# Sample rounds of a sparse-attention step: plain transposes for the probabilities, scores and compressed keys on smaller TensorE tiles

## The edit

Six edits in the sample stage. (1) `turn` uses plain transposes of the exponentials; `values` sums selected, window and compressed branches in three columns of the bank, and `copy_own` scales and adds them in three VectorE steps; the diagonal matrix goes, and a turn waits for two exponentials (the third turn for all four). The tile of new tokens is turned in one piece and multiplied by two value tiles, padded with zeros, one for each branch. (2) Selected scores use 64-row halves of TensorE: the second four pages are stored with their halves swapped, queries are laid in both halves, and the two banks' matmuls alternate; window and new scores use 64 rows too. (3) The second layer of the compressed keys runs on two column tiles of 64. (4) Compressed scores run on four column tiles of 32. (5) The prompt's compressed scores put the keys on the stationary side, 4 matmuls of 512 columns; ScalarE copies the bank and 4 transposes turn it. (6) GpSimd lays out 8 query blocks where it laid 4.

```diff
-    for pg in range(NPAGE):
-        which = page_id(sp, I, M, b, pg, "pages_sel")
-        sp.dma_start(S[:, pg], I["pages_sel"][bass.ds(which, 1)]...)
+    for pg in range(NPAGE):
+        pages = I["pages_sel"][pg // (NPAGE // 2)]
+        which = page_id(sp, I, M, b, pg, pages)
+        sp.dma_start(S[:, pg], pages[bass.ds(which, 1)]...)
...
-            dst = QB[half, s, j, at:at + HPG * STEPS].rearrange("p (h t) -> p h t", h=HPG)
-            nc.gpsimd.tensor_copy(dst, QS[half, j, :, bass.ds(b * STEPS, STEPS)]).then_inc(done, 1)
+            for x in range(halves):
+                place = (par + x) % 2
+                dst = QB[place * HD:(place + 1) * HD, s, j, at:at + HPG * STEPS].rearrange("p (h t) -> p h t", h=HPG)
+                nc.gpsimd.tensor_copy(dst, QS[half, j, :, bass.ds(b * STEPS, STEPS)]).then_inc(done, 1)
...  compress
-                for j in range(2):
-                    at = CKB[:, j * NB:(j + 1) * NB]
-                    pe.matmul(at, W2[:, 0, HD:3 * HD], HIDB[:, 0, 2 * j * NB:(2 * j + 1) * NB], start=True, stop=False)
-                    last = pe.matmul(at, W2[:, 0, 0:2 * HD], HIDB[:, 0, (2 * j + 1) * NB:(2 * j + 2) * NB], start=False,
-                                     stop=True)
+                keys = HIDB[:, 0, :].rearrange("p (j r c) -> p r j c", j=2, r=2)
+                for r in range(2):
+                    at = CKB[r * HD:(r + 1) * HD, :].rearrange("p (j c) -> p j c", j=2)
+                    last = pe.matmul(at, W2[:, 0, HD:2 * HD], keys[:, r], start=True, stop=True)
...  compressed_scores
-                for j in range(2):
-                    last = pe.matmul(ps[3][:, CSC], QBN[:, b % 2, j, :], CKT[:, j, :], start=(j == 0), stop=(j == 1))
+                for g in range(NKV):
+                    r = slice(g * GQ, (g + 1) * GQ)
+                    last = pe.matmul(ps[3][r, CSC], QBN[:, b % 2, g // 2, r], CKT[:, g // 2, :], start=True, stop=True)
...  scores
+                def group(at, g, swapped, keys):
+                    r, half = slice(g * GQ, (g + 1) * GQ), (g + swapped) % 2
+                    h = slice(half * HD, (half + 1) * HD)
+                    return pe.matmul(at[r, :], QBR[h, s, g // 2, r], keys(h, g // 2), start=True, stop=True)
...
-                for bank in range(2):
-                    groups(ps[bank][:, :], lambda j: SEL[s][:, 4 * bank:4 * bank + 4, j * PAGE:(j + 1) * PAGE]).then_inc(score, 1)
+                for g in range(NKV):
+                    for bank in range(2):
+                        last = group(ps[bank][:, :], g, bank,
+                                     lambda h, j: SEL[s][h, 4 * bank:4 * bank + 4, j * PAGE:(j + 1) * PAGE])
+                        if g == NKV - 1:
+                            last.then_inc(score, 1)
...  turn
-                if q == 0:
-                    pe.wait_ge(scaled, b + 1)
+                if q % 2 == 0:
+                    pe.wait_ge(expd, 4 * b + 2 + q)
...
-                        last = pe.matmul(turns[:, cols], PR[b % 2][:, at:at + w], DG[:, br, :], start=True, stop=True)
+                    last = pe.transpose(turns[:, m * P:(m + 1) * P], PR[b % 2][:, at:at + P], ident)
...  values
-                        last = pe.matmul(ps[3][r, SUM], PT[0:k, t, r], v[:, g * HD:(g + 1) * HD], start=(t == 0), stop=(t == 13))
+                for n, tiles in enumerate((selected, window, [(13, slice(0, NCS), CV[0:NCS, s, :])])):
+                    for m, (t, k, v) in enumerate(tiles):
+                        for g in range(NKV):
+                            r = slice(g * GQ, (g + 1) * GQ)
+                            last = pe.matmul(ps[3][r, SUMS[n]], PT[k, t, r], v[:, g * HD:(g + 1) * HD], start=(n + m == 0),
+                                             stop=(m == len(tiles) - 1), skip_group_check=True)
...  prompt_scores
-                        for h in range(HPG):
-                            last = pe.matmul(rows[:, t, j, :, h, :], QN[:, j, h, t * P:(t + 1) * P], CKD[:, j],
-                                             start=True, stop=True)
+                        at = 32 * (2 * t + j)
+                        last = pe.matmul(ps[5][at:at + 32, :].rearrange("p (h q) -> p h q", h=HPG),
+                                         CKD[:, j].rearrange("p r c -> p (r c)"), QN[:, j, :, t * P:(t + 1) * P],
+                                         start=True, stop=True)
...
+            def turn_prompt_scores():
+                pe.wait_ge(pscopied, 1)
+                for h in range(HPG):
+                    last = pe.transpose(ps[5][:, h * P:(h + 1) * P], PSC[:, h * P:(h + 1) * P], ident)
+                last.then_inc(psturned, 1)
...  scalar engine, between copy_turned(i - 2, 1) and copy_turned(i - 2, 2)
+                if i == NSEQ:
+                    act.wait_ge(pscore, 1)
+                    A.copy(PSC, ps[5][:, :]).then_inc(pscopied, 1)
...  scales
-                if b:
-                    dve.wait_ge(turned, 4 * b)
-                V.tensor_tensor(DG, ident.unsqueeze(1).broadcast_to([P, 2, P]),
-                                sm[:, s, 12:14].unsqueeze(2).broadcast_to([P, 2, P]), ALU.mult).then_inc(scaled, 1)
...  copy_own
-                V.tensor_copy(OWN, ps[3][:, SUM]).then_inc(own, 1)
+                s = b % 2
+                st.add(V.tensor_scalar(OWN, ps[3][:, SUMS[0]], sm[:, s, 12:13], None, ALU.mult))
+                st.add(V.scalar_tensor_tensor(OWN, ps[3][:, SUMS[1]], sm[:, s, 13:14], OWN, ALU.mult, ALU.add))
+                V.tensor_tensor(OWN, ps[3][:, SUMS[2]], OWN, ALU.add).then_inc(own, 1)
```

More of the change, by code:

```diff
@@ L103 @@
     PC = CV + 2 * NKV * HD
-    DIAG = PC + 2 * 64
-    PT = DIAG + 2 * P
+    VNEWW = PC + 2 * 64
+    PT = VNEWW + NKV * HD
     PROW = (QBR + 512, PT + 14 * P)
@@ L256, in load_pages @@
         for pg in pages:
-            which = page_id(eng, I, M, HIDDEN_FIRST[s], pg, "pages_raw")
+            which = page_id(eng, I, M, HIDDEN_FIRST[s], pg, I["pages_raw"])
             eng.dma_start(self.RAW[s % 2][:, pg], I["pages_raw"][bass.ds(which, 1)].rearrange("a p n -> p (a n)"))\
@@ L1258, in project @@
     KTP, KTN = view(M, Map.KTP, 4, SEQ), view(M, Map.KTN, 4, NEWTOK)
-    VP, VNEW = view(M, Map.VP, 2, 2, NKV, 3 * HD), view(M, Map.VNEW, NKV * HD)
+    VP, VNEW, VNEWW = view(M, Map.VP, 2, 2, NKV, 3 * HD), view(M, Map.VNEW, NKV * HD), view(M, Map.VNEWW, NKV * HD)
     GS, GL = view(M, Map.GS, 3, NSEQ), view(M, Map.GATEL, 3, NH, STEPS)
@@ L1513, in _ @@
             V.tensor_copy(VNEW[0:NEWTOK], KV4[0:NEWTOK, 2, 3])
-            V.tensor_copy(VNEW[NEWTOK:P], WN2[0:NEWTOK, 2, 1])
+            V.memset(VNEW[NEWTOK:P], 0.0)
+            V.memset(VNEWW[0:NEWTOK], 0.0)
+            V.tensor_copy(VNEWW[NEWTOK:P], WN2[0:NEWTOK, 2, 1])
         @block.gpsimd
@@ L1532, in small_operands, with page_id @@
     return M["kgain"][:, :], view(M, Map.PE + 32, 2), view(M, Map.PE, 2, 2, 8)
-def page_id(sp, I, M, b, pg, name):
-    return sp.value_load(M["pages"][0:1, bass.ds(b * NPAGE + pg, 1)], min_val=0, max_val=I[name].shape[0] - 1)
+def page_id(sp, I, M, b, pg, pages):
+    return sp.value_load(M["pages"][0:1, bass.ds(b * NPAGE + pg, 1)], min_val=0, max_val=pages.shape[0] - 1)
 HIDDEN_HERE = tuple(b for b in range(NSEQ) if b not in HIDDEN_FIRST)
@@ L1546, in load_raw_pages @@
     for pg in range(NPAGE):
-        which = page_id(sp, I, M, b, pg, "pages_raw")
+        which = page_id(sp, I, M, b, pg, I["pages_raw"])
         sp.dma_start(RAW[:, pg], I["pages_raw"][bass.ds(which, 1)].rearrange("a p n -> p (a n)")).then_inc(M["raw_in"][s], 16)
@@ L1558, in load_sequence, with queries_of @@
     for pg in range(NPAGE):
-        which = page_id(sp, I, M, b, pg, "pages_sel")
-        sp.dma_start(S[:, pg], I["pages_sel"][bass.ds(which, 1)].rearrange("a p n -> p (a n)")).then_inc(M["sequence_in"][s], 16)
-def queries_of(nc, QS, QB, b, s, done):
+        pages = I["pages_sel"][pg // (NPAGE // 2)]
+        which = page_id(sp, I, M, b, pg, pages)
+        sp.dma_start(S[:, pg], pages[bass.ds(which, 1)].rearrange("a p n -> p (a n)")).then_inc(M["sequence_in"][s], 16)
+def queries_of(nc, QS, QB, b, s, done, halves=1):
     for par in range(2):
@@ L1665, in samples @@
     CV, PC = view(M, Map.CV, 2, NKV * HD), view(M, Map.PC, 2, NB)
-    GS, VNEW = view(M, Map.GS, 3, NSEQ), view(M, Map.VNEW, NKV * HD)
+    GS, VNEW, VNEWW = view(M, Map.GS, 3, NSEQ), view(M, Map.VNEW, NKV * HD), view(M, Map.VNEWW, NKV * HD)
     QSN, QBN = view(M, Map.QSN, 2, HPG, NEWTOK), view(M, Map.QBN, 2, 2, P)
@@ L1673, in samples @@
     NCOL = WCOL + WIN
-    PR, PT, DG = [view(M, at, NCOL) for at in Map.PROW], view(M, Map.PT, 14, P), view(M, Map.DIAG, 2, P)
+    PR, PT = [view(M, at, NCOL) for at in Map.PROW], view(M, Map.PT, 14, P)
     sm, cm, OWN = view(M, Map.SMALL, 2, 32), view(M, Map.SMALL + 64, 16), view(M, Map.SMALL + 128, HD)
@@ L1678, in samples @@
     PTC, CV4 = view(M, Map.PTC, 2, NKV, P), view(M, Map.PTC + 2 * NKV * P, NKV, HD)
+    PSC = view(M, Map.GIVEN, HPG * P)
```

(80 more changed lines are left out.)

## What the kernel has to compute

```python
def nsa_mix(xn, qpos, ctx, w_qg, q_norm, w_o):
    qg = xn @ w_qg
    q = rms_norm(qg[..., :N_HEADS * HEAD_DIM].reshape(B, T, N_HEADS, HEAD_DIM), q_norm)
    gates = jax.nn.sigmoid(...).reshape(B, T, 3, N_HEADS)
    qn_g = to_groups(q)
    qr_g = to_groups(rope(q, qpos))
    # compressed branch; ctx['ck'] = rms_norm(gelu(blocks @ w1 + b1) @ w2)
    s = jnp.einsum('bghtd,bgnd->bghtn', qn_g, ctx['ck']) * SCALE
    p_cmp = masked_softmax(s, ctx['cend'][None, :] <= qpos[:, None])
    o_cmp = jnp.einsum('bghtn,bgnd->bghtd', p_cmp, ctx['cv'])
    # selected blocks (16 of 64 tokens, chosen by the sums of p_cmp) and the window of 512
    idx = select_blocks(p_cmp, qpos, ctx['ksb'].shape[2])
    o_sel = sel_attend(qr_g, idx, qpos, ctx['ksb'], ctx['vsb'])
    o_win = window_buffer(qr_g, qpos, ctx['wk'], ctx['wv'], ctx['wpos'])
    o = gates[0] * o_cmp + gates[1] * o_sel + gates[2] * o_win
    return o.reshape(B, T, N_HEADS * HEAD_DIM) @ w_o
```

## The kernel as it stood

| | before |
|---|---|
| median of 3 runs | 995.09 us (994.57 to 998.26) |
| the profiled execution | 986.72 us, span 984.8 us |
| mean granted TensorE clock | 0.971 |
| TensorE matmul busy | 920.0 us, 93% of the span |
| VectorE busy | 342.7 us, 35% |
| ScalarE busy | 274.7 us, 28% |
| GpSimd busy | 22.2 us, 2% |

### Its profile

One profiled execution on the slowest core, in us unless ns is written; L12 is line 12 of the kernel. 1 busy time (PEld: TensorE's weight loads), 2 busy tenths in 40 slices (PEclk: granted clock), 3 DMA queues, 4 the chain that ended last, 5 costly groups with the idle time before them and its releaser, 6 DMA issues. The chain is left out here.

```text
span 984.8 us, 14338 instructions
## 1 busy us (share of the span) xinstructions
PE 920.0 (93%) x5416; PEld 493.5 (50%) x5417; DVE 342.7 (35%) x1009; ACT 274.7 (28%) x594; POOL 22.2 (2%) x79
## 2 busy tenths in 40 slices
PE   4999999999999799979999999799968999999996
PEld 4776333343333344458877777455444333443332
DVE  2244022212222404371344544667444122312223
ACT  2131211121111211251456555466333111121111
POOL 0000000000000000030000000000000000000000
PEclk9999999999999899989999998899988999999998
DMA  9994999999999915367648656050059999999995
GB/s 319 364 398 152 368 410 408 408 409 409 408 409 403 379 34 224 142 235 234 214 149 273 234 183 214 9 215 1 1 189 410 408 409 409 409 410 409 409 408 205
DMA packets 92454, 287.55 MB, mean 292 GB/s; under 512 B 10256, under 2 KB 15760, under 8 KB 91351
## 3 DMA queue, kind: packets, MB, share of 16 engines
q1 hardware_dynamic: 91519, 282.92, 75.3%
q10 hardware_dynamic: 864, 3.67, 1.0%
HBM read 279.55 MB, written 15.50 MB: 300 GB/s over the span
## 5 line engine op out<-in xcount | busy, mean ns | idle before, releaser
L936 PE MATMUL bank<-arena 128*64 128x512 f32 x1024 | 235.1, 599 | 0.4 <-DMA arena<-in_w_gate_up 0.3
L936 PEld LDWEIGHTS bank<-arena 128*64 128x64 f32 x1024 | 68.2, 137 | 136.4 <-issue 132.2
L978 PE MATMUL bank<-arena,moe_hiddenT 128*64 128x512 f32 x512 | 113.8, 596 | 2.5 <-DMA arena<-in_w_down 2.5
L1149 DVE TENSOR_TENSOR residual<-bank,residual 128x512 f32<-128x512 f32 (+1 forms) x96 | 61.4, 682 | 58.4 <-PE bank L1004 58.4
L1127 DVE TENSOR_TENSOR moe_hidden<-moe_silu,bank 128x256 f32<-128x256 f32 x32 | 13.5, 421 | 185.1 <-ACT moe_silu L1066 185.1
L1066 ACT ACTIVATE moe_silu<-bank 128x256 f32<-128x256 f32 x32 | 12.3, 383 | 216.5 <-PE bank L936 216.4
L978 PEld LDWEIGHTS bank<-arena,moe_hiddenT 128*64 128x64 f32 x512 | 35.8, 137 | 66.8 <-issue 66.5
L278 PE MATMUL bank<-arena 128*128 128x256 f32 x192 | 45.6, 397 | 15.2 <-DMA arena<-in_pages_raw 12.4
L1140 DVE SCALAR_TENSOR_TENSOR moe_down_parts<-bank,moe_slot_weight,moe_down_parts 128x512 fp32r<-128x512 f32 x32 | 24.0, 751 | 97.4 <-ACT moe_down_parts L1086 97.4
L1004 PE MATMUL bank<-moe_down_parts,moe_scatter 128*128 128x512 f32 (+1 forms) x192 | 57.3, 421 | 0.1
L918 PE MATMUL bank<-moe_gather,ffn_x_parts 128*128 128x512 f32 x160 | 47.2, 430 | 3.5 <-DVE moe_gather L1119 2.6
(11 more groups left out here) (323 smaller groups left out, 1089.2 us busy)
## 6 DMA issues: line engine op xcount, KB each, us to landing
arena<-in_w_gate_up SPq DMA_DIRECT2D x128, 1024.0 KB, 18.4
arena<-in_w_down SPq DMA_DIRECT2D x64, 1024.0 KB, 18.5
arena<-in_pages_raw SPq DMA_DIRECT2D x36, 256.0 KB, 4.5
arena<-in_pages_sel SPq DMA_DIRECT2D x32, 256.0 KB, 3.5
upper_b<-in_pages_sel SPq DMA_DIRECT2D x32, 256.0 KB, 3.6
out_new_win_sample<-in_state_win SPq DMA_DIRECT2D x1, 8064.0 KB
arena<-in_w_kv SPq DMA_DIRECT2D x3, 2048.0 KB, 21.1
upper_b<-in_pages_raw SPq DMA_DIRECT2D x24, 256.0 KB, 3.2
```

The costliest lines, as they stand in the source:

```text
L936: last = pe.matmul(ps[e % 2][g * CAP:(g + 1) * CAP, :], XS[:, k, x * CAP:(x + 1) * CAP], w[:, :, g, :], start=(k == 0), stop=(k == KD - 1))
L978: last = pe.matmul(ps[3 + half][x * CAP:(x + 1) * CAP, :], HT[:, x, c, m * CAP:(m + 1) * CAP], RW[:, (n + x) % RING, c, half * 512:(half + ...
L1149: V.tensor_tensor(hv, scatter_bank(p, m)[0:rows, :], hv, ALU.add).then_inc(added, 1)
```

## Measured

The kernel now needs 1.1% less time.

| | before | after |
|---|---|---|
| median | 995.09 us (5 runs, 989.70 to 998.26) | 979.35 us (5 runs, 976.81 to 988.99) |
| ratio after / before | | 0.9893, 95% interval 0.9849 to 0.9938 |
| the profiled execution | 986.72 us, span 984.8 us | 988.99 us, span 986.9 us |

The ratio puts the change at 1.1%, some 10 us; the forecast of 22 us was about twice that. The two medians lie 15.7 us apart, but this ratio came again when the changed kernel was repeated (0.9896), and beside the later kernels the kernel before had medians of 988 to 992 us, so the text goes by some 10 us. Single executions of either kernel spread by more than 1% with the mean granted clock of TensorE, so the profiled execution after is longer than the one before although the medians stand the other way.

A forecast was written before the change was run, and what follows sets the result against it. The prediction took two chains, on VectorE and ScalarE, to bound the sample rounds. Six rounds give 15 us, the last two some 3 us each, first round and prompt's scores about 1 us: 22 us, so 973 us, range 960 to 985 us.

The forecast's parts named there:

- The ordinary round: Sample rounds, from values to values: a round of 18.6 us loses about 2.5 us.
- two chains, one on VectorE and one on ScalarE: Sample rounds: TensorE looks full, but its order leaves little slack to these chains; not all of its 4 us comes through.
- first turn to values: Part of a sample round: only the turns' own lengths go, about 1.3 us.
- values to first turn: Part of a sample round: turns start 1.6 us earlier without the diagonal matrix; longer output scaling takes 0.5, leaving 1.1 us.
- ScalarE's table loads stay: Sample rounds, between the copies of the turned tiles: the table loads of 1.28 us remain.
- A round loses about 2.5 us: 15 us in the six rounds: The six sample rounds with hidden-layer work: each loses about 2.5 us, 15 us in all.
- the first round and the prompt's scores: Sample stage: these lose about 1 us, beside the six rounds and the last two.
- The last two ... lose some 3 us each: The last two sample rounds, without hidden-layer work to fill them: some 3 us less each.
- What follows only starts earlier: Everything behind the sample rounds: no gain of its own beyond the 22 us sum, only an earlier start.
- The rival, a lower clock in every round and 1002 us: Sample rounds: idle TensorE gets its lower clock, values and scores take half as long again; about 1002 us; slower: chance 0.05.

## Looking back

### Why the prediction was wrong

The forecast was 973 us, 22 us less; the medians came out at 979.35 against 995.09 us, and the ratio of 0.9893 puts the gain at some 10 us. The direction was right and the size twice too large. The main cause that the traces show is one late load: it took 5.1 us in one round, half of what five shorter rounds had gained.

**The ordinary round: right in kind, 0.4 us too large.** A round runs from the value matmuls of one sequence to those of the next, and the transposes of the probabilities (the turns) lie between. The forecast let two chains, one on VectorE and one on ScalarE, set it and gave the round 2.5 us: 1.3 us from first turn to values, 1.1 us from values to first turn. Measured were 1.09 and 0.99 us, rounds of 16.54 us in place of 18.62 us. (The 1.1 us has a slip in its working: the end of the second exponential and that of VectorE's diagonal matrix, 566.0 and 567.8 us, lie 1.8 us apart and not 1.6 us.) That it takes both halves of the change was shown by parts: with the turns alone the rounds took 17.42 us, with the smaller tiles alone 18.58 us, because TensorE then waits 1.59 us for VectorE's diagonal matrix; only together do they give 2.1 us. It was also right that ScalarE's table loads stay: 1.28 us before and after. The Trainium skill, "ScalarE: Activation LUTs", section What ACT_TABLE_LOAD costs, gives about 1283 ns for the load itself, and the trace agrees.

**"A round loses about 2.5 us: 15 us in the six rounds": the step that failed first.** It took every round to be alike, looked at compute engines only and so put the wait for loads at nothing. In one of the rounds TensorE needs raw pages (the input of a sequence's hidden layer) whose load stands in the queue behind eight page loads for another sequence, each about 1 us to issue. The kernel before waited 0.73 us there; with a shorter round TensorE came sooner than the load, waited 4.17 us, and the round took 21.66 us (20.84 in a second trace). Loading these pages ahead of the wait for the values brought that round to 16.54 us and the five rounds from first to sixth values from 88.48 to 83.09 us; before they took 93.47 us. So half of what these rounds had gained was lost to one late load. That is the largest part of what was missing, shown in the traces; the whole times could not separate it (982.49 us with the early load and 982.19 us without, ratios 0.9878 and 0.9896, intervals of half a per cent either way). Up to the sixth values the trace has a gain of 7.1 us, where the forecast had 15 us for the six rounds and about 1 us for the first round and the prompt's scores. Of the difference 5.1 us are the late load, 2.1 us the five rounds at 2.1 in place of 2.5 us, and 1.5 us a low clock at the start of the stage (32 matmuls of the hidden layer took 8.65 in place of 7.12 us).

**"The last two ... lose some 3 us each": the last lost nothing.** The one before it shrank by 4.2 us, more than was forecast. In the last, the stretch from the last group sums (the matmul that adds up the compressed probabilities of the last sequence) to the start of the prompt's attention took 19.93 us before and 20.00 us after: VectorE does the softmax of the samples and of the prompt there, 15.4 us busy between 620 and 640 us where TensorE is busy for 13.5 us, and turns made shorter on TensorE only wait for it. With the last output put earlier in VectorE's queue TensorE's wait for it fell from 1.48 to 0.34 us and the stretch by only 0.5 us: the stage then ended 0.3 us after VectorE did.

**"What follows only starts earlier": nearly.** From the start of the prompt's attention to the last matmul 342.36 us were measured, 339.73 us before: 2.5 us of it are the first scores and transposes after the last wait, which ran at a granted clock of 0.52 in place of 1.00 (8 transposes in 1.97 us against 1.18 us).

By stretches of the two traces: 2.1 us gained up to the first values, 5.0 us in the five rounds, 3.7 us in the last two, 2.6 us given back behind, 8.1 us in all; a second trace of the changed kernel gives 9.8 us. This is about the gain of the ratio, but the sum begins behind the first 64 matmuls of the stage. Up to there the changed kernel's trace had lost 10.3 us, 6.5 us of it in these matmuls, which is why its span is 2.1 us longer and not 8.1 us shorter. So the sum fits the times only if that loss is mostly absent from executions without a profile, and no run shows whether it is.

**The rival, a lower clock in every round and 1002 us: not borne out in the rounds**, the ordinary ones of which have a granted clock of 1.00 in the changed kernel as before. The clock mattered where the forecast did not look. Two clearings of padding that the change put at the end of VectorE's queue lengthen TensorE's wait ahead of the sample stage from 1.02 to 1.74 us, and in four of four traces of the full change with them the next 64 matmuls took 13.7 us in place of 7.2 us. With the clearings on GpSimd the wait was 1.02 us again and the matmuls took 7.18 us. The wait is not the whole cause: with the plain turns alone it was 1.74 us too, and the matmuls took 7.18 us. The ratio to the kernel before stayed at 0.9892 with the clearings moved; so this stretch makes up most of why the profiled execution after was longer than the one before, and is not shown to be part of the difference in the times.

### What to carry to other kernels

A saving per round is not multiplied by the rounds until each round has been looked at for what ends it: in this kernel one of them ended on a load that had 0.7 us of slack too little already, and one on VectorE. A wait of half a microsecond for a load is the first row to price when the work ahead of it is to become shorter: here it grew from 0.73 to 4.17 us. Where two engines arrive at the same point within 0.2 us of each other, as TensorE and VectorE did at the first turn, one of them made faster gains little there: 0.2 us with the turns alone, nothing with the tiles alone, 1.0 us with both.

### What the runs showed of the hardware

- TensorE's clock stayed at 0.50, the 1.2 GHz level, through 13.69 us in which matmuls ran without a gap, and rose only after them; with two clearings moved from VectorE to GpSimd, and a wait that was 0.7 us shorter ahead of them, the same matmuls ran at 1.00 from the start. With only the turns changed they ran at 1.00 behind the longer wait too, so the wait alone does not decide. The Trainium skill, "TensorE: Matmul & The Clock Gate", section What's actually happening, says that activity releases the low clock; the trace agrees in that the clock rose during work, but only behind those 13.69 us.
- The mean granted clock goes with the time of an execution. The kernel before took 983.61 us at 0.973 and 997.51 us at 0.960, the changed kernel 977.16 us at 0.971 and 985.75 us at 0.962: a spread as large as the change. At 0.968 to 0.974 the changed kernel took 976.8 to 980.1 us, and the kernel before, beside which it was repeated, 983.6 to 991.0 us.
- By busy time a plain transpose of 128x128 float32 took 0.17 us (17.6 us for 104), each of the two instructions of a matmul 0.16 us (31.0 us for 192): what was won is the second instruction, not a cheaper one.
